# Where the output projection's first products stand in a layer's attention

**Trace summary.** One profiled execution on the slowest core, in us unless ns is written; L12 is line 12 of the kernel. 1 busy time (PEld: TensorE's weight loads), 2 busy tenths in 40 slices (PEclk: granted clock), 3 DMA queues, 4 the chain that ended last, 5 costly groups with the idle time before them and its releaser, 6 DMA issues.

```text
span 1518.9 us, 21721 instructions
## 1 busy us (share of the span) xinstructions
PE 1437.6 (95%) x7514; PEld 1175.1 (77%) x7514; DVE 1033.1 (68%) x1645; ACT 716.8 (47%) x1245; POOL 570.5 (38%) x509
## 2 busy tenths in 40 slices
PE   4989899999999999999999799899999999999998
PEld 1877567778888888887787588677778888888886
DVE  2468777567678667758879778788876444445445
ACT  3333666444332333224555645588875544443222
POOL 2331545343232232321135422475543444444443
PEclk9999999999999999999999899999999999999999
DMA  8230850222465346333997222010002333333331
GB/s 353 63 99 1 295 178 29 84 98 85 132 186 152 96 140 193 110 111 122 259 244 169 78 73 72 14 57 1 1 25 74 89 106 96 96 97 111 97 97 70
DMA packets 138257, 169.16 MB, mean 111 GB/s; under 512 B 8308, under 2 KB 96632, under 8 KB 137152
## 3 DMA queue, kind: packets, MB, share of 16 engines
q1 hardware_dynamic: 132928, 159.44, 33.1%
q0 software_dynamic: 4608, 8.39, 3.3%
q10 hardware_dynamic: 640, 0.26, 0.1%
HBM read 165.94 MB, written 2.14 MB: 111 GB/s over the span
## 4 chain that ended last, share of the span: by engine, by line
PE 76%; DVE 8%; DMA 5%; issue 5%; ACT 4%; POOL 3%; SPq 0%; POOLq 0%; ACTq 0%; DVEq 0%
PE ps L568 21%; PE ps L569 20%; PE ps L570 20%; PE ps L1728 4%; PE ps L1540 3%; PE ps L1741 2%; PE ps L1743 2%; DMA start_w<-in_ada_w_dram 2%; DMA fast_more<-in_ffn_w_down_dram 2%; PE ps L1637 1%; POOL raw L2569 1%; PE ps L1062 1%; DMA raw<-in_ffn_w_down_dram 1%; POOL ssum L2742 1%; ACT prob L1573 1%
## 5 line engine op out<-in xcount | busy, mean ns | idle before, releaser
L560 POOL TENSOR_TENSOR w_lo<-raw,w_hi 128x1024 fp32r<-128x1024 f32 (+1 forms) x116 | 276.0, 2380 | 473.5 <-ACT w_hi L554 473.5
L568 PE MATMUL ps<-hT_hi,w_hi 128*128 128x512 f32 (+1 forms) x1096 | 387.4, 353 | 4.4 <-DVE hT_lo L2156 3.7
L569 PE MATMUL ps<-hT_lo,w_hi 128*128 128x512 f32 (+1 forms) x1096 | 384.8, 351 | 0.0
L570 PE MATMUL ps<-hT_hi,w_lo 128*128 128x512 f32 (+1 forms) x1096 | 382.5, 349 | 0.0
L568 PEld LDWEIGHTS ps<-hT_hi,w_hi 128*128 128x128 f32 x1096 | 207.2, 189 | 41.3 <-DVE hT_lo L2156 5.6
L570 PEld LDWEIGHTS ps<-hT_hi,w_lo 128*128 128x128 f32 x1096 | 206.4, 188 | 28.9
L569 PEld LDWEIGHTS ps<-hT_lo,w_hi 128*128 128x128 f32 x1096 | 207.1, 189 | 26.8
L554 ACT ACTIVATE w_hi<-raw 128x1024 fp32r<-128x1024 f32 (+1 forms) x137 | 142.3, 1041 | 97.2 <-PE ps L570 78.0
L1602 POOL TENSOR_SCALAR prob<-prob,small 128x768 f32<-128x768 f32 (+3 forms) x108 | 86.0, 797 | 118.7 <-DVE small L1593 118.7
L568 PE MATMUL ps<-w_hi,hT_hi 128*128 128x512 f32 (+1 forms) x288 | 111.3, 387 | 6.6 <-DVE hT_lo L903 2.9
L2459 DVE SCALAR_TENSOR_TENSOR conv_b<-ps,convw,conv_b 128x511 f32<-128x511 f32 (+1 forms) x63 | 39.7, 658 | 114.4 <-ACT conv_b L2402 114.4
(11 more groups left out here) (306 smaller groups left out, 2851.3 us busy)
## 6 DMA issues: line engine op xcount, KB each, us to landing
raw<-in_ffn_w_up_dram SPq DMA_DIRECT2D x84, 512.0 KB, 3.9
ada_w_up<-in_ada_w_dram SPq DMA_DIRECT2D x48, 512.0 KB, 4.1
ada_w<-in_ada_w_dram SPq DMA_DIRECT2D x32, 512.0 KB, 4.8
raw<-in_ffn_w_down_dram SPq DMA_DIRECT2D x56, 256.0 KB, 4.1
raw<-in_ffn_w_down_dram SPq DMA_DIRECT2D x21, 512.0 KB, 3.5
fast_more<-in_ffn_w_down_dram SPq DMA_DIRECT2D x38, 256.0 KB, 3.8
start_w<-in_ada_w_dram SPq DMA_DIRECT2D x8, 1024.0 KB, 8.4
raw<-in_ffn_w_down_dram POOLq DMA_DIRECT2D x24, 256.0 KB, 5.9
```

The source lines that it names most:

```text
L560: by.tensor_tensor(split_to(w_lo, phase, m, width), split_from(phase, m, width), split_to(w_hi, phase, m, width).bitcast(F32), ALU.subtrac ...
L568: nc.tensor.matmul(outp, s_hi, m_hi, start=first, stop=False, skip_group_check=True)
L569: nc.tensor.matmul(outp, s_hi, m_lo, start=False, stop=False, skip_group_check=True)
L570: return nc.tensor.matmul(outp, s_lo, m_hi, start=False, stop=last, skip_group_check=True)
```

**Old kernel.**

| What | Value |
|---|---|
| median of 3 runs | 1519.82 us (1517.5 to 1522.52) |
| the profiled execution: time, span | 1520.7 us, 1518.9 us |
| PE busy | 1437.6 us, 95% of the span |
| DVE busy | 1033.1 us, 68% |
| ACT busy | 716.8 us, 47% |
| POOL busy | 570.5 us, 38% |
| chain that ended last, share of PE | 76% |
| granted TensorE clock, mean of the span | 0.987 of full speed |

**Reference program.**

```python
def attend(q, k, v, mask=None, sink=None):
    s = jnp.einsum('bqhgd,bkhd->bhgqk', q, k).astype(jnp.float32) * (HEAD_DIM ** -0.5)
    m = jnp.max(s, axis=-1, keepdims=True)
    e = jnp.exp(s - m)
    den = jnp.sum(e, axis=-1, keepdims=True)
    p = (e / den).astype(v.dtype)
    return jnp.einsum('bhgqk,bkhd->bqhgd', p, v)

def mixer_c(h, hc, w_qkv, w_out, q_g, k_g, cos, sin, need_ctx):
    ...
    y = global_latent_attention(q, k_all, v_all) @ w_out
```

**Change tried.** The four H go to slots 5, 6, 7 and 9 (before: 5, 8, 11 and 14). The W of tile n begin at slot 9, 24 or 37 (before: 17, 29 and 41) and come as two in neighbouring slots, then one slot without, instead of one in each of eight slots. Y comes 12 slots behind the first W (before: 9). Each pair of W waits for the output of its own group; before, the first W waited for all four groups of the tile.

```diff
+FIRST_HALF_AT = (9, 24, 37)
...
-    at = {3 * u + 5: [("H", u, 0)] for u in range(4)}
+    at = {u + 5 + u // 3: [("H", u, 0)] for u in range(4)}
     for first, n in ((0, LAST_TURNS[0]), (6, LAST_TURNS[1])):
         for b in range(2):
             at.setdefault(first + 2 * b, []).append(("R", n, b))
-    for n in range(OUT_DONE[1]):
-        first = 3 * (C_KV * n + 5) + 2
+    for n, first in enumerate(FIRST_HALF_AT):
         for k in range(KC):
-            at.setdefault(first + k, []).append(("W", n, (k,)))
-        at.setdefault(first + KC + 1, []).append(("Y", n, 0))
+            at.setdefault(first + 3 * (k // 2) + k % 2, []).append(("W", n, (k,)))
+        at.setdefault(first + 3 * KC // 2, []).append(("Y", n, 0))
     return at
...
-                            if k == (4 if l == 0 else 0):
-                                pe.wait_ge(s(f"o_split{l}"), 2 * per_tile * (g + 1))
+                            if l == 0 and k == 4:
+                                pe.wait_ge(s("o_split0"), 2 * per_tile * (g + 1))
+                            if l and k % 2 == 0:
+                                pe.wait_ge(s("o_split1"), 2 * (per_tile * g + k // 2 + 1))
                             mm = out_half0(pe, l, g, k, first_half_acc(l, g))
```

**Outcome.** The kernel needs nearly the same time, 0.36% more.

| | before | after |
|---|---|---|
| median of 7 runs each | 1520.54 us (1517.5 to 1522.52) | 1525.40 us (1523.52 to 1528.55) |
| ratio after to before | | 1.0036, 95% interval 1.0026 to 1.0046 |
| span of the profiled execution | 1518.9 us | 1521.7 us |
| first score of round 2 to the first product behind attention | 154.38 us | 159.14 us |

What follows compares the result with a forecast made beforehand. TensorE was taken to bound layer 1's attention, each round lasting its products plus its waits. Waits 1.3, lost shadow 0.7, last eviction 1.0 and splits 1.8 made 4.8 us slower: 1524.2 us, range 1519.5 to 1527.5.

Steps and rivals of the forecast that it cites:

- Two products behind both scores do not cover the wait ahead of the second score: Layer 1's attention, tiles 0 and 1: eight rounds with both products behind the scores wait 0.57 us each, 4.3 in all.
- The eviction of tile 1 right ahead of the first product of tile 2 makes that round wait about 1.3: Layer 1's attention, where tile 2's products begin: eviction and product share one bank, so that round waits about 1.3 us.
- A product leaves the shadow of the last softmax, 0.7: End of layer 1's attention: one fill product no longer stands in the last softmax's wait, 0.7 us more.
- The last eviction ahead of the last group's copies, 1.0: End of layer 1's attention: the last eviction, about 1.2 us on ScalarE, now precedes the last group's copies, 1.0 us more.
- Three weight splits close together, 1.8: Layer 1's attention: three splits of 1.06 us come almost together ahead of one round's first exponential, 1.8 us more.
- The way to "not slower" in the prediction: Splits and evictions fit ScalarE's idle time, early fill hides the waits wholly: near 1519 us; within 0.3% had chance 0.47.

**Why the prediction was right.**

The main cause of the 4.9 us (1520.54 to 1525.40, ratio 1.0036) is where the change put the steps of layer 1's attention in the engines' order, not the grouping of the products by heads. With the change's pairs and their waits for single groups kept, and only the places of products and evictions changed, the kernel took 0.9998 of the time before (0.9988 to 1.0008), and attention, from its round 2 to the first product behind it, 153.76 us instead of 159.14, against 154.38 before. A round is one group's four scores with the transposes and products of the group before; a product is a fill product of the output projection (three matmuls), an eviction ScalarE's copy and square of a tile's finished columns, which frees their PSUM bank. The terms, each as a step of the prediction:

- **Two products behind both scores do not cover the wait ahead of the second score.** Right in kind, a little small. The forecast for rounds 3 to 14 was 6.7 us of waits against 5.4, 1.3 more; it was 7.3 against 5.4, 1.9 more. The term that was mis-sized is the wait of a round with both products behind: 0.57 was taken, 0.65 to 0.69 measured (0.30 where a query turn stands ahead), because the score that had waited also takes 0.80 us to the next matmul instead of 0.70. With one product ahead of the scores and one behind, such rounds took 9.94 to 9.99 instead of 10.6.
- **The eviction of tile 1 right ahead of the first product of tile 2 makes that round wait about 1.3.** Measured 1.18 (in the 7.3). Of this 0.67 is the second score's wait, which the rounds with both products behind the scores have too. The bank costs the other 0.51: the first product starts 2.48 us after the round's first score instead of 2.08, and takes 0.79 to the next matmul instead of 0.70 (the view of waits lists 0.23). The Trainium skill's page "Perfetto Trace Analysis", section "Matmuls", says that independent matmul groups should rotate through PSUM banks, so that one is evacuated while the next is computed; the trace agrees, with these 0.51 us as the price here of keeping one bank.
- **A product leaves the shadow of the last softmax, 0.7.** Measured 0.70: the time from round 15's first score to the last group's transposes fell by 0.69, with two fewer products there that now cost 1.39 further ahead.
- **The last eviction ahead of the last group's copies, 1.0.** Measured 0.90; with it put back alone that stretch went from 10.00 to 9.10 us.
- **Three weight splits close together, 1.8.** Measured 1.26 in the round that they delay, so this term was 0.5 too large. The forecast did not see what hangs on it: with the splits put back alone, attention gets only 0.42 us shorter, since the early products then wait for a query turn that ScalarE reads behind a split. In the kernel before, the moved splits alone cost 2.05, of which 0.74 in the next round, where no product covers probabilities that come late. What the splits cost depends on the fill around them.

The measured terms, 1.90 + 0.70 + 0.90 + 1.26, make up the 4.76 us of the trace; they must, since they divide one stretch of time, and what shows the causes is the kernels with single steps moved. The forecast sum was 4.8: its two misses, 0.6 too little for the waits and 0.5 too much for the splits, cancelled, and that the sum came out so near is luck. The forecast of 1524.2 us lies only 4.4 above the 1519.82 known then, and gave "within 0.3%" (0.47) slightly more chance than the outcome, slower by over 0.3% (0.45); the measured 0.36% lies so near this border, with an interval of 0.26% to 0.46%, that the runs do not settle on which side it falls. The way to "not slower" in the prediction, that splits and evictions fit into ScalarE's idle time, holds only where the round has a wait already. In a round without one an eviction cost 1.5 us: with the pairs placed around the scores but each eviction put right behind its last product, ScalarE stood 1.76 us ahead of the eviction until this product was done, the exponential behind it came 1.6 us later than in a round without eviction, and the kernel stayed at 1.0014 of the time before (1.0005 to 1.0023). The Trainium skill's page "TensorE: Matmul & The Clock Gate", section "Architectural detail: the array is 16× 32×32, not 1× 128×128", calls ScalarE's queue a strict FIFO; the trace agrees, since an exponential behind an eviction started only when it had ended (at 1034.94 us, the eviction's square having begun at 1034.36 for 0.58).

What stays open: the time between runs of one kernel spreads by 4 to 7 us, so the single terms rest on traces of one execution each. Rounds that an edit leaves alone agree well between such traces: with the last eviction moved alone, rounds 3 to 14 agree with the changed kernel's within 0.03 us. Timed over many runs are the whole change and the two kernels with the places of the products changed; the kernels with splits or last eviction moved alone ran once each.

**What to carry to other kernels.**

Fill on an engine that takes its steps in order covered only the next wait behind it: find the instruction that waits, and put the fill before it, not merely into the same round. Spreading fill more evenly, two products a round, did not pay here by itself (7.3 us of waits against 5.4); count the rounds that hold a wait before and after. Small steps on a helper engine (evictions, splits) were free in a round in which the main engine waits anyway (1.11 us of wait with an eviction, 1.12 in a round of the kernel before with the same fill and no eviction), and cost their full length, and what they themselves wait for, ahead of an operation that it needs (1.5 us).

**What the hardware showed.**

A score of four matmuls that had to wait took longer than one that followed at once: 0.97 us against 0.86 by the records, and 0.80 to 0.81 against 0.70 to the next matmul, in all eight rounds of the changed kernel in which a matmul follows such a score without a wait of its own. With the start of the second score 0.57 us late, such a wait cost 0.67 us in all, where the view of waits lists 0.41. A product that had waited for its bank showed the same: 0.79 us to the next matmul instead of 0.70, and 0.5 us in all where the view lists 0.23.
